# When a decoder kernel adds up its layer norm sums: other slots of the pass

**Profile.** How to read it: one execution, slowest core, us unless ns; L and a number is a source line. 1 busy time by engine, 2 the same in 40 slices (tenths; PEclk the granted TensorE clock), 3 DMA queues, 4 the chain that set the end, 5 groups by cost and what they waited for, 6 DMA issues and landing times.

```text
span 2681.4 us, 57456 instructions; the slowest of 8 cores (2674.4 to 2681.4 us)
## 1 busy us (share of the span) xinstructions
PE 2556.7 (95%) x19028; PEld 1493.7 (56%) x19028; DVE 1752.9 (65%) x4904; ACT 1063.0 (40%) x2339; POOL 383.6 (14%) x718
## 2 busy tenths in 40 slices
PE   5999999999999999999999999999999989999994
PEld 3666656555565555555555444465555555555552
DVE  2566631877658777577765877767765787677645
ACT  1444410544325444154441544244441534344444
POOL 2111111111111111111111111111111221111110
PEclk8999999999999999999999999999999999999997
DMA  9666577767676666766667877876667989966673
GB/s 167 120 116 112 90 125 124 127 121 126 103 125 110 107 102 102 127 113 105 105 103 126 132 127 124 138 123 106 105 104 117 160 146 159 159 107 109 104 134 116
DMA packets 116158, 323.49 MB, mean 121 GB/s; under 512 B 12576, under 2 KB 42016, under 8 KB 115744
## 3 DMA queue, kind: packets, MB, share of 16 engines
q0 software_dynamic: 105888, 299.35, 68.4%
q1 hardware_dynamic: 9984, 20.47, 2.4%
HBM read 610.69 MB, written 8.39 MB: 231 GB/s over the span
## 4 chain that ended last, share of the span: by engine, by line
PE 83%; DVE 8%; issue 4%; DMA 2%; ACT 1%; DVEq 0%; POOL 0%; ACTq 0%; POOLq 0%
PE psum L499 53%; PE psum L532 19%; PE psum L601 2%; PE psum L586 2%; PE psum L575 2%; PE psum L545 2%; DMA arena<-mask 2%; DVE arena L841 1%; PE psum L509 1%; PE psum L560 1%; DVE arena L872 1%; DVE arena L892 0%; DVE arena L884 0%; DMA arena<-wO 0%; DVE arena L975 0%
## 5 line engine op out<-in xcount | busy, mean ns | idle before, releaser
L499 PE MATMUL psum<-arena 128*128 128x512 bf16 (+2 forms) x11120 | 1699.1, 310 | 50.1 <-DVE arena L997 18.4
L499 PEld LDWEIGHTS psum<-arena 128*128 128x128 bf16 x11120 | 908.4, 98 | 742.6 <-issue 76.9
L532 PE MATMUL psum<-arena 128*128 128x512 bf16 (+3 forms) x3584 | 534.0, 310 | 7.8 <-DVE arena L892 4.9
L872 DVE CUSTOM_DVE_ANT_0 arena<-psum,arena 128x256 f32<-128x256 f32 x608 | 270.3, 481 | 308.5 <-PE psum L575 307.1
L532 PEld LDWEIGHTS psum<-arena 128*128 128x128 bf16 x3584 | 295.3, 98 | 238.1 <-issue 12.0
L761 ACT ACTIVATE arena<-arena 128x257 f32<-128x257 f32 x608 | 303.3, 502 | 134.0 <-DVE arena L872 130.5
L1090 POOL DMA_DIRECT2D arena<-wA x272 | 144.9, 534 | 1125.7 <-PE psum L499 930.3
L1075 DVE SCALAR_TENSOR_TENSOR arena<-psum,arena 128x640 f32<-128x640 f32 (+3 forms) x128 | 101.0, 789 | 200.2 <-PE psum L532 200.1
L884 DVE TENSOR_SCALAR arena<-arena 128x256 bf16<-128x256 f32 x608 | 187.9, 351 | 62.9 <-DVE arena L879 53.6
L714 ACT ACTIVATE arena<-arena 128x640 f32<-128x640 f32 (+3 forms) x128 | 112.8, 892 | 289.4 <-DVE arena L987 289.4
L685 ACT ACTIVATE arena<-psum,arena 128x640 f32<-128x640 f32 (+3 forms) x128 | 98.2, 767 | 277.7 <-PE psum L499 277.6
(11 more groups left out here) (85 smaller groups left out, 1985.8 us busy)
## 6 DMA issues: line engine op xcount, KB each, us to landing
arena<-wA POOLq DMA_DIRECT2D x272, 512.0 KB, 6.1
arena<-wG POOLq DMA_DIRECT2D x128, 512.0 KB, 5.4
arena<-wO POOLq DMA_DIRECT2D x128, 512.0 KB, 5.6
arena<-wE POOLq DMA_DIRECT2D x128, 64.0 KB, 5.8
arena<-xT SPq DMA_DIRECT2D x4, 1536.0 KB, 11.5
arena<-xT SPq DMA_DIRECT2D x4, 1280.0 KB, 9.0
outT<-arena SPq DMA_DIRECT2D x16, 320.0 KB, 2.2
arena<-wP POOLq DMA_DIRECT2D x32, 128.0 KB, 5.6
```

Source lines behind the costliest of these rows:

```text
L499: mm = pe.matmul(out[:, c:d], lhsT=W[:, dc, :], rhs=xh(p, dc, a + c, a + d), start=(dc == 0), stop=(dc == DC - 1))
L532: mm = pe.matmul(out[:, a:b], lhsT=W[:, c, :], rhs=ab(p, c)[:, a:b], start=(k == 0), stop=(k == DC - 1))
L872: dve.tensor_tensor_reduce(out=SC[:, k, hd, 0:256], in0=score_bank[:, hd * 256:hd * 256 + 256], in1=pair[:, hd, :], scale=-0.125, scalar=S ...
```

**Timings so far.**

| what | value |
|---|---|
| median time | 2682.49 us (2681.8 to 2682.58) |
| the profiled execution's own time | 2682.97 us |
| its span | 2681.4 us |
| TensorE (PE) busy | 2556.7 us (95%) |
| VectorE (DVE) busy | 1752.9 us (65%) |
| ScalarE (ACT) busy | 1063.0 us (40%) |
| chain that ended last | PE 83%, DVE 8%, issue 4%, DMA 2%, ACT 1% |

**Computes.**

```python
def layer_norm(x, gain, bias):
    mu = jnp.mean(x, axis=-1, keepdims=True)
    var = jnp.mean(jnp.square(x - mu), axis=-1, keepdims=True)
    return (x - mu) * lax.rsqrt(var + LN_EPS) * gain + bias

def hybrid_layer(x, p_i, ...):
    h = jnp.einsum('bsd,dc->bsc', x, w_in) + b_in
    q, k, v, g_attn, u_pool, g_pool = jnp.split(h, SPLIT_POINTS, axis=-1)
    a = banded_sink_attention(q, k, v, sinks, bias_hqk, valid) * jax.nn.silu(g_attn)
    b = multiscale_pool(u_pool, w_pool, pool_scale) * jax.nn.silu(g_pool)
    mix = jnp.einsum('bsc,cd->bsd', jnp.concatenate([a, b], axis=-1), w_out)
    ple = jax.nn.sigmoid(x @ w_gate_ple) * (p_i @ w_ple)
    return layer_norm(DEEPNORM_ALPHA * x + mix + ple, ln_gain, ln_bias)
```

**Patch.** The 16 additions stood in slots 3 to 18. They now stand in slots 2, 3, 6, 7, 10, 12, 15, 16, 19, 21, 24, 25, 28, 30, 33 and 34, the squares one slot ahead of each. The three groups of 15 root steps, which began in slots 25, 29 and 33 with four steps to a slot, begin in slots 37, 41 and 45.

```diff
-ADD_AT = 3
...
-        for d in range(16):
-            self.slots[2 + d].square.append(d)
-            self.slots[ADD_AT + d].add.append(d)
+        calm = [n for n, s in enumerate(self.slots) if n >= 2 and s.kind != "g"]
+        for d, n in enumerate([n for k, n in enumerate(calm) if k % 3 < 2][:16]):
+            self.slots[n - 1].square.append(d)
+            self.slots[n].add.append(d)
         for k in range(3):
-            self.slots[25 + 4 * k].part.append(k)
+            self.slots[37 + 4 * k].part.append(k)
             for i in range(4):
-                self.slots[25 + 4 * k + i].root += [(k, 4 * i + m) for m in range(4) if 4 * i + m < NROOT]
+                self.slots[37 + 4 * k + i].root += [(k, 4 * i + m) for m in range(4) if 4 * i + m < NROOT]
```

**Effect.** The edit hardly moved the run time (+0.35%).

The changed kernel took 2693.38 us (median of 7 executions) against 2682.49 us. In three of the 7 executions the cores of one die ran at a lower clock; the ratio leaves these out: 1.0035, with a 95% interval of 1.0023 to 1.0048. The change made the kernel slower by about 9.5 us. The experiments ran on another chip, whose cores 4 to 7 show a mean granted clock of about 0.98 in every kernel, the one before included (2707.8 us there); so beside each ratio the median span of cores 0 to 3 is given, whose clock is about 0.99 on both chips.

A forecast was written before the change was run, and what follows sets the result against it. TensorE, busy 95% of the span, was taken to bound the kernel, so only its idle time counts. Gains and losses of 5 to 8 us in layer four's pass A and about 1 us in five passes nearly cancel: 2681.5 us, range 2673 to 2690.

The forecast's parts named there:

- That TensorE idles only where VectorE's queue is behind: Where the change acts, TensorE, busy 95% of the span, was said to idle only where VectorE's queue has fallen behind.
- the passes of five blocks: Five passes with 5.1 us slots: about 1 us gained early and about 1 us lost late in each.
- some 95%: VectorE's forecast load in a five-block pass's late stretch: 69% before, plus 11 us of root steps in 40 us.
- 0.38 us of the queue: Forecast length of one root step on VectorE; 45 steps make about 17 us of a pass.
- Pass A of layer four: Slots of about 3.3 us: 5 to 8 us regained, then 5 to 8 us of new TensorE idle time in late slots.
- the 82% for VectorE in the late slots: Pass A of layer four: late slots already 82% busy on VectorE (16.49 of 20 us), so 17 us of steps overfill them.
- The strongest way to the other side: Late backlog delays the last attention blocks, on which the first output chunk waits, 2 us in each of seven passes: about 2695 us.
- The early gain: TensorE idle time regained early: 5 to 8 us in pass A of layer four, 1 us in each of five five-block passes.

**Why the prediction was wrong.**

The forecast was 2681.5 us, a sum near zero, with 2673 to 2690 us as its range; the time was 2693.38 us. The main cause: the root steps were moved into the slots where VectorE does the pooling over 16 tokens, the longest. There TensorE has to wait for VectorE: TensorE's idle time grew by 23.2 us in slots 37 to 49 of the seven passes that hold root steps, and fell by only 13.2 us in slots 2 to 36. With the same steps late but kept out of slots 39 to 43, cores 0 to 3 took 2669.5 us, against 2679.4 for the kernel before; with the additions put back and the steps late, 2694.8.

**That TensorE idles only where VectorE's queue is behind: right for what the change added.** The waits of TensorE that grew most are those for VectorE, on the value product (11.2 to 17.3 us) and on the scores (0.5 to 4.0 us). Before, the largest in pass A of layer four (6.4 of 13.0 us from 2080 to 2240) was for ScalarE's tanh; that VectorE stood behind this too was not shown.

**The step that failed: the passes of five blocks, priced at 1 us gained early and about 1 us lost late in each of five.** The mechanism was the right one, a late stretch too full beside the longest pooling, but its size was off. In these five passes TensorE's idle time grew by 1.0 to 3.6 us each in slots 37 to 49, 11.1 us together, against some 5 forecast; in slots 2 to 36 it fell by 2.7 us together, against 5. So the five passes cost 8.4 us where they were to cost nothing, and that is most of the loss. (Their slots 37 to 49 became 23.6 us longer and their slots 2 to 36 13.4 us shorter, but 12.8 us of both are TensorE's own sums over the partitions, which moved with the steps and cost nothing.) Three things hid it:
- The load was taken as a mean over 40 us: 69% plus 11 us of steps gave "some 95%", which sounds like just enough. But VectorE's idle time cannot all be filled. In slots 39 to 45 of pass A of layer two, 8.9 us of new work met 8.7 us of idle time, and 5.8 us of idle time were left, as gaps between its own instructions: at 86% busy VectorE was already what TensorE waited for. With the steps kept out of slots 39 to 43 it was 83% busy there, and TensorE did not idle.
- A step is not 0.38 us of the queue. That is a mean over steps on two blocks and on one; a step on two blocks lasts 0.42 us, and where such steps stand next to each other they start 0.53 us apart.
- No row of before shows what a step costs late. Where the steps stood, beside shorter poolings, TensorE idled 0.2 to 2.0 us in slots 25 to 36 of these five passes (0.66 us in the one that the forecast read); in each pass that was less than what the steps came to cost late. That the heavier pooling makes the difference is shown by leaving out one of its four additions: slots 37 to 45 of all seven passes became 15.6 us shorter, and TensorE's idle time in slots 37 to 49 grew by 9.7 us instead of 23.2.

Of these uneven stretches the Trainium skill, "Perfetto Trace Analysis", section "Optimization Strategy", says that the most-contended engine can change over time within a kernel, and that gaps are to be looked for within each regime. This case's trace agrees: VectorE is busy 65% over the span, yet in slots 39 to 45 of pass A of layer two TensorE, busy 95% of the span, waits 3.7 us for it.

On the length of a step, the Trainium skill's "VectorE: DVE Perf Modes", section "The TRN2 errata — SBUF-src ops pay a fixed extra latency per instruction", gives (N+151)/0.96 ns for an fp32 tensor-tensor addition; for 256 elements that is an estimate of 424 ns. The trace agrees, with 422 ns for the tensor-tensor root steps of that shape, and what it adds is the 0.1 us between dependent ones.

**Pass A of layer four: right.** It was to gain 5 to 8 us early and lose as much late. TensorE's idle time fell by 5.9 us in slots 2 to 36 and grew by 7.0 us in slots 37 to 49. The whole pass is 2.0 us shorter all the same, because in slots 2 to 36 TensorE's own work, without the sums, took 3.4 us less: its granted clock there was 0.96 to 0.98 before and 1.00 after. One reading was off without harm: the 82% for VectorE in the late slots (2200 to 2220 us) takes in slots 34 to 36, which still held root steps; from slot 37 on it was 72% busy (32.2 of 44.6 us). Pass A of layer three, of four blocks and not priced, gained 4.6 us of idle time and lost 5.2.

**The strongest way to the other side, 2 us in each of seven passes by a delay of the last attention blocks, about 2695 us: the time was nearly right, the place was not, so the match is luck.** Slot 49 and the first output chunk, where that wait would show, did not get longer (0.0 to 0.1 us in every pass). Nearly all of the loss is in slots 41 to 45, on blocks ahead of the last ones. From slot 46 on in five of the seven passes, and from slot 48 in the other two, the slots are as long as before, within 0.2 us.

**The early gain: about right in sum, elsewhere than forecast.** 5 to 8 us in pass A of layer four and 5 us in the five-block passes make 10 to 13 us; 13.2 us of idle time came back, 5.9 of them in pass A of layer four and 4.6 in the pass that was not priced. With the additions alone moved off the g slots, cores 0 to 3 took 2675.6 us against 2679.4.

**What to carry to other kernels.**

When work on an engine with spare time is moved, look at the very slots where the work lands, and not at a mean over several. Count as free there only the time in which the engine waits for the one that bounds the kernel (2.9 of 8.7 us here), and count the work start to start where its instructions depend on each other; what did not fit was paid about one for one, even though the engine is a third idle over the span. The stall of such work beside a light neighbour does not give its price beside a heavier one: TensorE idled 0.2 to 5.5 us a pass in the slots where the root steps stood, and 1.0 to 7.0 us more than before where they stand now. Before a longer stretch is called a loss, take out what the bounding engine's own work moved into it: here 18 of 42 us. Periodic work can be kept off the heavy slots by name, as the additions were kept off the g slots here; the same care for the root steps turned a loss of 9 us into a gain of 7 to 10 us.

**What was not expected of the hardware.**

On the chip of the experiments, cores 4 to 7 ran at a granted clock of 0.97 to 0.99 (median 0.98) in all kernels, cores 0 to 3 at 0.985 to 0.993 (median 0.988); the kernel before took 2707.8 us there and 2682.49 on the other chip, a difference of 25 us, over twice the one under study. Only cores 0 to 3 agreed between the chips (2679.4 us there, 2678.3 us here).
